# A decoder layer on eight cores: the feed forward begins with three weight pieces instead of two on each token group

## The diff under test

The number of pieces that run group by group goes from two to three (AHEAD), so the order of pieces becomes f1 0, f1 1, f1 2, f2 0, f1 3, f2 1, ... f2 12, f1 15, and then f2 13 to 15. The memory keys and values of the sample tokens move to other addresses, and the load of the third f1 piece follows the second directly. VectorE updates the last rows (group 3) ahead of the normalising of group 2. The squares of group 3 are taken and summed in the first token group of the feed forward (under its third piece) rather than in the second, and the root of group 2 comes after the seventh unit.

```diff
+AHEAD = 3
@@ places
-        self.Kcm = sb("Kcm", [128, 4, 4, 256], BF16, ws[8])
-        self.Vcm = sb("Vcm", [128, 4, 2, 512], BF16, ws[10])
+        self.Kcm = sb("Kcm", [128, 4, 4, 256], BF16, ws[12])
+        self.Vcm = sb("Vcm", [128, 4, 2, 512], BF16, ws[14])
@@ plan
-        self.ff = [("f1", 0), ("f1", 1)]
-        for j in range(2, NJ):
-            if j - 2 < NJ - TAIL:
-                self.ff.append(("f2", j - 2))
+        self.ff = [("f1", j) for j in range(AHEAD)]
+        for j in range(AHEAD, NJ):
+            self.ff.append(("f2", j - AHEAD))
             self.ff.append(("f1", j))
-            if j == NJ - 1:
-                break
@@ pe_f1_unit
-        if gi == 0 and j < 2:
+        if gi == 0 and j < AHEAD:
             pe.wait_ge(*self.d_wf[j]("f1", j, 3))
@@ pe_ffn
-            for j in range(2):
+            for j in range(AHEAD):
                 for ft in range(4):
                     self.pe_f1_unit(j, gi, ft)
                     if gi == 0 and j == 0 and ft == 0:
                         self.pe_rstat("s3", 3, 3)
                     if gi == 0 and 3 <= 4 * j + ft <= 6:
                         self.pe_rstat("s4", 2, 4 * j + ft - 3)
-                    if gi == 1 and j == 0:
+                    if gi == 0 and j == 2:
                         self.pe_rstat("s4", 3, ft)
@@ act_rows
-            for j in range(2):
+            for j in range(AHEAD):
                 for ft in range(4):
                     if gi == 0 and 3 <= 4 * j + ft <= 6:
                         self.act_rsq("s4", 2, 4 * j + ft - 3)
-                    if gi == 1 and j == 0:
+                    if gi == 0 and j == 2:
                         self.act_rsq("s4", 3, ft)
                     self.act_relu2(j, gi, ft)
-            if gi < 2:
-                self.act_rroot("s4", 2 + gi)
+                    if gi == 0 and 4 * j + ft == 6:
+                        self.act_rroot("s4", 2)
+            if gi == 0:
+                self.act_rroot("s4", 3)
@@ dve_ffn
+        for q in range(4):
+            self.dve_update("2", 3, q)
         for g in (2, 3):
-            if g == 3:
-                for q in range(4):
-                    self.dve_update("2", 3, q)
             for q in range(4):
                 self.dve_next("3", g, q)
@@ pool_ffn
-            if k < 2:
+            if k < AHEAD:
                 for ft in range(4):
-                    g.wait_ge(*(self.mm("XO", 1, 4 * ft + 3) if k == 0 else self.mm("XO", 2, 4 * ft + 3)))
+                    if k == 0:
+                        g.wait_ge(*self.mm("XO", 1, 4 * ft + 3))
+                    elif k == 1:
+                        g.wait_ge(*self.mm("XO", 2, 4 * ft + 3))
                     g.dma_start(...)
                 continue
-            if k == 2:
-                g.wait_ge(*self.mm("SM", 1))
-            elif k == 3:
+            if k == 3:
                 g.wait_ge(*self.mm("XO", 3, 15))
                 g.wait_ge(*self.hq("3", 3, 3))
```

More of the change, by code:

```diff
@@ L434, in plan @@
         for gi in range(3):
-            for j in range(2):
+            for j in range(AHEAD):
                 for ft in range(4):
                     add(("F1", j, gi, ft), "A")
-        self.ff = [("f1", 0), ("f1", 1)]
-        for j in range(2, NJ):
-            if j - 2 < NJ - TAIL:
-                self.ff.append(("f2", j - 2))
+        self.ff = [("f1", j) for j in range(AHEAD)]
+        for j in range(AHEAD, NJ):
+            self.ff.append(("f2", j - AHEAD))
             self.ff.append(("f1", j))
-            if j == NJ - 1:
-                break
         self.ff += [("f2", j) for j in range(NJ - TAIL, NJ)]
-        for kind, j in self.ff[2:]:
+        for kind, j in self.ff[AHEAD:]:
             if kind == "f1":
@@ L457, in plan @@
                 add(("FT", gi, dc), "D")
-        self.hid_order = [(j, gi, ft) for gi in range(3) for j in range(2) for ft in range(4)]
-        self.hid_order += [(j, gi, ft) for j in range(2, NJ) for ft in range(4) for gi in range(3)]
+        self.hid_order = [(j, gi, ft) for gi in range(3) for j in range(AHEAD) for ft in range(4)]
+        self.hid_order += [(j, gi, ft) for j in range(AHEAD, NJ) for ft in range(4) for gi in range(3)]
         self.stats = {}
@@ L1043, in pe_ffn @@
                         self.pe_rstat("s4", 2, 4 * j + ft - 3)
-                    if gi == 1 and j == 0:
+                    if gi == 0 and j == 2:
                         self.pe_rstat("s4", 3, ft)
-        for k, (kind, j) in enumerate(self.ff[2:], 2):
+        for k, (kind, j) in enumerate(self.ff[AHEAD:], AHEAD):
             if kind == "f1":
```

## What the kernel has to compute

```
def rmsnorm(x, g):
    return x * rsqrt(mean(x * x, -1) + EPS) * g

x = x + rmsnorm(mixed @ w_out, g_mix_post)
x = x + rmsnorm(memory_attention(rmsnorm(x, g_mem_pre), mem_k, mem_v, w_xq, w_xo), g_mem_post)
hf = square(relu(rmsnorm(x, g_ffn_pre) @ w_ff1))      # 2048 -> 8192
x = x + rmsnorm(hf @ w_ff2, g_ffn_post)               # 8192 -> 2048
```

## Where the time went without the edit

| what | value |
|---|---|
| median of 3 runs | 1811.86 us (1809.95 to 1813.53) |
| the profiled execution's own time | 1812.66 us |
| span of the slowest core in it | 1811.6 us (the cores: 1787.8 to 1811.6) |
| PE (TensorE matmul) busy | 1628.2 us, 90% |
| DVE (VectorE) / ACT (ScalarE) busy | 673.1 us, 37% / 533.6 us, 29% |
| L1027 PE matmul (f1), 3072 of them | 454.6 us, idle before them 18.0 us, ended by DVE `mixed` L1724 |
| L1058 PE matmul (f2), 2496 of them | 364.7 us, idle 0.0 us |
| granted TensorE clock, whole core / 1240 to 1280 us | 0.96 / 1.00 |

### Its profile

The page is one execution under the profiler, slowest core; times in us unless marked ns, Lnnn a source line. Parts: engine busy times, 40 slices in busy tenths (PEclk is TensorE's granted clock), DMA queues, the critical chain, the costliest instruction groups (busy, mean ns, idle before and its releaser), DMA issues.

```text
span 1811.6 us, 32125 instructions; the slowest of 8 cores (1787.8 to 1811.6 us)
## 1 busy us (share of the span) xinstructions
PE 1628.2 (90%) x11936; PEld 1114.7 (62%) x11952; DVE 673.1 (37%) x1372; ACT 533.6 (29%) x1016; POOL 69.8 (4%) x138
## 2 busy tenths in 40 slices
PE   4599999985699998866779999999999999999994
PEld 1256565553488887754456666666666666666663
DVE  2212331115544154654410554334553335531157
ACT  2123321110166346546445111221112221123221
POOL 1000000101001000000000000000000000000000
PEclk9799999997899999988889999999999999999997
DMA  9934586996997553489554433424424334244345
GB/s 221 181 96 154 163 163 159 182 172 111 162 229 144 97 157 120 113 178 200 145 94 94 94 68 73 94 53 88 85 57 94 67 74 94 53 88 82 99 119 168
DMA packets 101671, 221.26 MB, mean 122 GB/s; under 512 B 10384, under 2 KB 72336, under 8 KB 96912
## 3 DMA queue, kind: packets, MB, share of 16 engines
q0 software_dynamic: 17488, 111.87, 35.1%
q1 hardware_dynamic: 84032, 107.33, 21.0%
HBM read 287.60 MB, written 43.44 MB: 183 GB/s over the span
## 4 chain that ended last, share of the span: by engine, by line
PE 79%; DMA 9%; DVE 6%; ACT 3%; issue 2%; SPq 0%; ACTq 0%; POOL 0%; DVEq 0%; POOLq 0%
PE bank L1027 24%; PE bank L1058 20%; PE bank L665 7%; PE bank L857 6%; PE bank L652 5%; PE bank L1072 4%; PE bank L742 3%; PE bank L812 2%; PE bank L637 2%; DMA wall<-w_in_l 2%; DMA vbufA<-v_scr 2%; DMA q_scr<-qst 2%; PE bank L827 2%; DMA xr<-xm_r 2%; PE bank L833 1%
## 5 line engine op out<-in xcount | busy, mean ns | idle before, releaser
L1027 PE MATMUL bank<-mixed,w 128*128 128x384 bf16 (+1 forms) x3072 | 454.6, 310 | 18.0 <-DVE mixed L1724 18.0
L1027 PEld LDWEIGHTS bank<-mixed,w 128*128 128x128 bf16 x3072 | 300.8, 98 | 167.1 <-issue 21.1
L1058 PE MATMUL bank<-hid,w 128*128 128x384 bf16 (+1 forms) x2496 | 364.7, 308 | 0.0
L1058 PEld LDWEIGHTS bank<-hid,w 128*128 128x128 bf16 x2496 | 243.3, 97 | 119.3
L1817 DVE TENSOR_TENSOR YA<-YA,bank 128x384 f32<-128x384 f32 (+1 forms) x288 | 138.7, 509 | 409.3 <-PE bank L1058 399.8
L1450 ACT ACTIVATE rl<-bank 128x384 f32<-128x384 f32 (+1 forms) x192 | 87.6, 456 | 585.5 <-PE bank L1027 585.4
L652 PE MATMUL bank<-hT,wall 128*128 128x384 bf16 (+2 forms) x832 | 133.0, 319 | 29.6 <-DVE hT L1513 16.0
L1817 DVE TENSOR_TENSOR YB<-YB,bank 128x384 f32<-128x384 f32 (+1 forms) x288 | 138.3, 509 | 28.5 <-PE bank L1058 19.5
L652 PEld LDWEIGHTS bank<-hT,wall 128*128 128x128 bf16 x832 | 82.4, 100 | 78.0 <-issue 44.9
L857 PE MATMUL bank<-mixed,wo 128*128 128x256 bf16 (+1 forms) x1024 | 119.3, 276 | 3.2 <-DVE mixed L1682 3.2
L665 PE MATMUL bank<-wall,hT 128*128 128x512 bf16 x544 | 120.4, 383 | 0.0
(11 more groups left out here) (153 smaller groups left out, 1237.0 us busy)
## 6 DMA issues: line engine op xcount, KB each, us to landing
w<-w_ff_l POOLq DMA_DIRECT2D x30, 2048.0 KB, 14.7
wall<-w_in_l POOLq DMA_DIRECT2D x32, 512.0 KB, 20.4
x_scr<-Y SPq DMA_DIRECT2D x24, 512.0 KB, 6.9
wo<-w_out_l POOLq DMA_DIRECT2D x16, 512.0 KB, 16.0
x<-xp SPq DMA_DIRECT2D x8, 768.0 KB, 11.1
x<-xm SPq DMA_DIRECT2D x8, 768.0 KB, 9.9
xr<-xm_r SPq DMA_DIRECT2D x12, 512.0 KB, 6.0
xr<-x_scr SPq DMA_DIRECT2D x12, 512.0 KB, 8.4
```

Of the source, the lines that this page charges most:

```text
L1027: m = pe.matmul(out=bk[:, 0:hi - lo], lhsT=w[:, ft, c, :], rhs=self.mixed[:, c, lo:hi], start=(c == 0), stop=(c == 15))
L1058: m = pe.matmul(out=bk[:, 0:hi - lo], lhsT=self.w2[k % 4][:, cc, dc * 128:(dc + 1) * 128], rhs=self.hid[j % 3][:, cc, lo:hi], start=(cc == ...
```

## Forecast, written ahead of the run

TensorE was taken to bound the kernel from the feed forward's start, apart from two pauses; removing them and their clock loss, 8.98 + 9.06 + 2.4 + 2.05 = 22.5 us, gives 1811.9 - 22.5 = 1789.4 us. Predicted: 1789.5 us, range 1785 to 1797 us.

## Timing with the edit

New time over old: 0.9896, so faster.

| | before | changed |
|---|---|---|
| median, measured together | 1810.9 us (1808.52 to 1813.53, 4 runs) | 1791.21 us (1788.55 to 1794.83, 4 runs) |
| ratio | | 0.9896, 95% interval 0.9873 to 0.9918 |
| cores of the profiled execution | 1787.8 to 1811.6 us | 1766.3 to 1788.3 us |
| granted clock, core 0 | 0.960 | 0.966 |

The account below looks back on a forecast made before the run.

Parts of the forecast that it names:

- both pauses and their clock loss go: Start of the feed forward: TensorE's pauses of 8.98 and 9.06 us vanish with 2.4 and 2.05 us clock loss, 22.5 us.
- 4.45 us were said for the clock: TensorE behind the two pauses: 2.4 us lost in the first 16 matmuls, 2.05 us in 128 of 260 columns.
- the update of the last rows fits into VectorE's idle time: VectorE, free at 866.7 us and idle 15.3 us: the 13.6 us update fits there and ends near 880.3 us.
- the third rows are ready 3.6 us before TensorE comes: Ahead of the second token group: normalising ends at 886.7 us, 3.6 us early; late row loads may use part.
- the 890.3 us said: TensorE leaves the first token group at 890.3 us or later, rather than 879.7 us, with 10.6 us more work there.
- everything behind the two pauses moves up whole: Everything behind the pauses is bound by TensorE and moves up whole, with the same work and tail; saving 22.5 us.
- the stretch ahead of the feed forward was taken as unchanged: Ahead of the feed forward: TensorE's entry into the first group taken at 856.7 us, with no term for change before it.
- The forecast of 1789.5 us: Whole kernel: 1811.9 - 22.5 = 1789.4 us, given as 1789.5 us, range 1785 to 1797 us; faster 0.93.
- The way by which it might have ended slower: Four row loads each hold VectorE 10.88 us; TensorE waits 38.0 us, 2.4 us clock; time 1829.8 us; slower 0.03.

## Afterwards

### Why the prediction was right, and what it left out

Main cause: TensorE stood still twice at the start of the feed forward, 8.97 or 8.98 us and 9.06 us on every core, while VectorE normalised the next rows, and ran at half clock for a few us behind each pause. The change covers both. From the first matmul of the feed forward to its first down projection the cores gained 82.61 + 27.89 - 87.87 = 22.6 us in the mean (one piece of 27.89 us more is now in that stretch); the whole kernel went from 1810.9 to 1791.21 us, ratio 0.9896 (0.9873 to 0.9918).

- Said: both pauses and their clock loss go, 8.98 + 9.06 + 2.4 + 2.05 = 22.5 us. Right: 22.6 us in the mean of the cores. That the two agree to 0.1 us is in part luck, since the terms were read on core 0, which itself gained 23.15 us. Some 0.5 us of the difference were small delays that the sum left out: before the change the sums of squares of the last rows came late between the units of the second token group, and two of these units took 2.78 and 2.96 us rather than 2.60 us. The matmuls of the up projection have 0.0 us of idle time before them rather than 18.0 us, and 450.0 us of busy time rather than 454.6 us (4.45 us were said for the clock).
- Said: the update of the last rows fits into VectorE's idle time, and the third rows are ready 3.6 us before TensorE comes. Right, with more room: ready at 886.0 us, needed at 892.35 us, and the margin is 6.3 us on every core. TensorE came 2 us later than the 890.3 us said, which left out the four sums of squares that moved into its first group. VectorE was done with the rows before them at 860.2 rather than 866.7 us: its longest wait for a row load was 7.6 us rather than 10.9 us, and 12.1 us when the third weight load was held back again.
- Both parts of the change are needed. With three pieces and the old order of the last rows the kernel took 1799.44 us (ratio 0.9954), with a pause of 9.05 us ahead of the third token group only. With two pieces and the new order it took 1798.66 us (ratio 0.9928), with a pause of 6.7 to 11.0 us ahead of the second group only.
- What the sum left out: that everything behind the two pauses moves up whole was right, but the stretch ahead of the feed forward was taken as unchanged. The third weight load, no longer held back, ran against the stores of the updated residual rows (x2). On the slowest core two of them took 34.8 and 32.3 us to land rather than 18.9 and 17.0 us, ScalarE waited 5.8 us for them before it could write its outputs into the buffer they are read from, and the last output units of the cross attention took 17.8 rather than 13.7 us there, 1.2 us more in the mean of the cores. With that load held back until where it was before, and all else as changed, they took 13.8 us on that core and 14.56 us in the mean (14.61 before the change), and no store was waited for. That took the term away in the trace; the whole time was 1788.84 us beside 1791.73 us for the changed kernel in the same round of runs, too near to tell by the times (ratios 0.9844 to 0.9909 and 0.988 to 0.9937).
- With it the sum is 22.6 - 1.2 to 22.6 - 4.1, 18.5 to 21.4 us. Measured were 18.8 us by the ratio, but its interval of 14.8 to 23.0 us holds the sum without the term as well, so the term is shown by the traces and not by the times. The forecast of 1789.5 us was 1.7 us too low; 1.0 us of that nearness is luck, since it started from 1811.9 us and the kernel before came out at 1810.9 us.
- The way by which it might have ended slower, four row loads that each hold VectorE up for 10.9 us ahead of the third rows, did not come: on the slowest core the waits for the four loads of the last rows were 1.2 us or less. They were issued from 856.6 us on, when the weights had landed (the last issued at 824.9 us, at most 24.6 us to landing).

### What to carry to other kernels

When an engine pauses for the last steps of a chain (here a root and a normalising pass), look for two things: work of the paused engine that can stand in front of the wait, and steps of the chain that stand behind work they don't need. Here each closed one of two pauses, and on the slowest core the slow clock behind the pauses was worth a quarter of them again (4.6 us for 18.0 us). And before a load is moved up, look at which other transfers are under way then and who waits for them: a store that nobody waited for before can become the wait.

### What the runs showed of the hardware that was not expected

- Two stores of 512 KB, issued on the sync engine's queue and under way when five weight loads of 512 KB were issued together, took 24.9 to 34.8 us to land over the 8 cores, against 16.2 to 22.8 us before and 15.1 to 22.0 us with four of the loads held back. On core 0 the engines moved 198 and 199 GB/s in the stretches of 36 us with and without the five loads. The bandwidth was the same; the share changed, 73.9% of the engines' time for the weights rather than 53.6%.
- The instruction that issues such a store took 0.5 us as a rule, but one of them, beside the weight loads, took 12.27 us on core 0 and 8.20 us before the change. That the five loads lengthen it is not shown: over the cores it took 4.5 to 13.8 us in the changed kernel and 4.3 to 11.7 us before.
- Behind pauses of the same length the slow clock cost unequal amounts; why is open. In the kernel before, the first pause was 8.97 or 8.98 us on all cores and the second 9.06 us. The first 16 matmuls behind the first took 4.06 to 5.28 us, by core, against 2.64 us at full clock, and the 128 matmuls of 260 columns behind the second 15.88 to 16.96 us, against about 14.3 us.
